# Order of the work inside one step of the banded attention stage: sinks, low parts, places, weight splits and a router turn

**Profiler page.** One profiled execution on the slowest core, in us unless ns is written; L12 is line 12 of the kernel. 1 busy time (PEld: TensorE's weight loads), 2 busy tenths in 40 slices (PEclk: granted clock), 3 DMA queues, 4 the chain that ended last, 5 costly groups with the idle time before them and its releaser, 6 DMA issues.

```text
span 2141.2 us, 37943 instructions
## 1 busy us (share of the span) xinstructions
PE 1998.4 (93%) x11351; PEld 1569.0 (73%) x11352; DVE 1570.3 (73%) x1958; ACT 1396.4 (65%) x1880; POOL 474.5 (22%) x625
## 2 busy tenths in 40 slices
PE   6989898978894999999999999999999999999994
PEld 4778777867783788877787777877776778676583
DVE  4566466656676799988897787887885788685596
ACT  4566667654422688887786676776785677574484
POOL 2222223545432111111111111111111111121013
PEclk9999999979995999999999999999999999999997
DMA  6101001121126899999999898998997899796695
GB/s 221 40 20 30 20 21 59 43 86 60 61 81 193 313 362 380 369 380 345 316 374 311 286 345 283 349 355 295 321 369 238 289 342 330 266 325 242 218 347 193
DMA packets 249636, 507.49 MB, mean 237 GB/s; under 512 B 44502, under 2 KB 61708, under 8 KB 249324
## 3 DMA queue, kind: packets, MB, share of 16 engines
q1 hardware_dynamic: 233948, 463.25, 60.9%
q0 software_dynamic: 15632, 43.53, 7.9%
HBM read 472.09 MB, written 38.55 MB: 238 GB/s over the span
## 4 chain that ended last, share of the span: by engine, by line
PE 80%; DVE 6%; SPq 5%; issue 3%; ACT 3%; DMA 2%; POOL 1%; ACTq 0%; DVEq 0%; POOLq 0%
PE bank L1100 30%; PE bank L1122 16%; PE bank L873 10%; PE bank L1134 7%; PE bank L1151 3%; SPq L509 3%; PE bank L973 2%; PE bank L954 2%; PE bank L901 2%; PE bank L1090 1%; PE bank L1068 1%; PE bank L1106 1%; SPq L520 1%; PE bank L943 1%; PE bank L927 1%
## 5 line engine op out<-in xcount | busy, mean ns | idle before, releaser
L1931 DVE TENSOR_TENSOR w_low<-gu_w,w_high 128x1024 fp32r<-128x1024 f32 x528 | 618.8, 1222 | 224.2 <-ACT w_high L1467 215.3
L1467 ACT CAST w_high<-gu_w 128x1024 fp32r<-128x1024 f32 x528 | 537.8, 1052 | 241.7 <-PE bank L1122 125.3
L1100 PE MATMUL bank<-w_high,x_high 128*128 128x512 f32 x1056 | 416.6, 394 | 2.2 <-DVE w_low L1931 2.2
L1100 PE MATMUL bank<-w_high,x_low 128*128 128x512 f32 x1056 | 414.3, 392 | 0.0
L1100 PE MATMUL bank<-w_low,x_high 128*128 128x512 f32 x1056 | 413.6, 392 | 0.0
L1931 DVE TENSOR_TENSOR w_low<-dn_w,w_high 128x1024 fp32r<-128x1024 f32 x264 | 315.6, 1227 | 24.1 <-ACT w_high L1467 19.3
L1467 ACT CAST w_high<-dn_w 128x1024 fp32r<-128x1024 f32 x264 | 270.1, 1050 | 24.8 <-PE bank L1100 19.5
L1100 PEld LDWEIGHTS bank<-w_high,x_high 128*128 128x128 f32 x1056 | 199.2, 189 | 45.5 <-DVE w_low L1931 2.9
L1100 PEld LDWEIGHTS bank<-w_high,x_low 128*128 128x128 f32 x1056 | 198.9, 188 | 42.7
L1100 PEld LDWEIGHTS bank<-w_low,x_high 128*128 128x128 f32 x1056 | 199.3, 189 | 41.8
L1122 PE MATMUL bank<-w_high,act_high 128*128 128x512 f32 x528 | 216.3, 410 | 0.0
(11 more groups left out here) (244 smaller groups left out, 3193.5 us busy)
## 6 DMA issues: line engine op xcount, KB each, us to landing
gu_w<-in_w_gate_up SPq DMA_DIRECT2D x528, 512.0 KB, 10.5
dn_w<-in_w_down SPq DMA_DIRECT2D x132, 1024.0 KB, 14.2
w_st<-in_w_in SPq DMA_DIRECT2D x14, 512.0 KB, 3.8
xt<-in_x SPq DMA_DIRECT2D x8, 512.0 KB, 9.9
wo_sb<-in_w_out SPq DMA_DIRECT2D x2, 2048.0 KB, 10.6
x<-in_x SPq DMA_DIRECT2D x8, 512.0 KB, 4.0
residual_rows<-x SPq DMA_DIRECT2D x8, 512.0 KB, 2.8
h_rows<-h SPq DMA_DIRECT2D x8, 512.0 KB, 2.9
```

The costliest lines, as they stand in the source:

```text
L1100: mm = pe.matmul(bank[:, 2 * h + g, :], a[:, k, :], b, start=False, stop=last)
L1467: act.copy(w_high[:, u % RING, :], src).then_inc(high_ready, 1)
L1931: dve.tensor_tensor(w_low[:, u % RING, :], raw, w_high[:, u % RING, :], ALU.subtract).then_inc(split_ready, 1)
```

**Starting point.**

| | us |
|---|---|
| median of 3 timed runs | 2144.29 (2141.59 to 2145.52) |
| span of the profiled execution | 2141.2 |
| TensorE busy in it (matmul) | 1998.4 (93%) |
| VectorE busy | 1570.3 (73%) |
| ScalarE busy | 1396.4 (65%) |
| GpSimd busy | 474.5 (22%) |

**Task.**

```python
h = rms_norm(x, attn_norm)
proj = h @ w_in + b_in                       # q/k/v of both head groups
sb = stick_breaking_attention(...)           # 8 heads of 64, 1024 tokens
s = q.k * scale + rel_bias                   # sliding window: 128 queries see 256 keys
p = softmax(concat([s, sink]), -1)[..., :-1] # one sink logit per head
sw = p @ v
mixed = concat([rms_norm(sb), rms_norm(sw)], -1)
x = x + mixed @ w_out + b_out
logits = rms_norm(x, ffn_norm) @ w_router + b_router      # 32 experts
top 4 per token, softmax of the four, rows sorted by expert
x = x + sum over the 4 experts of gate * ((clamped SwiGLU of gate_up) @ w_down)
out = rms_norm(x, final_norm)
```

**Patch.** Five calls change their place and one table changes; no instruction is added, none is taken away.

- Sinks (VectorE): from step 4t+4 to step 4t+3, and to the head of the step's work. ScalarE's exponential of them stays in step 4t+4 and is now the first piece in its `out_stage`.
- Split of the output weights: from two blocks in each of steps 2, 3, 5 and 6 to one or two blocks in steps 2 to 7, and behind the other pieces of a step instead of ahead of them.
- Low part of the mixed rows (VectorE): ahead of the places, which are in the same step for another tile; before, behind them.
- Second turn of the normed rows (TensorE): still in step 4t+17, but at the head of the step, ahead of a quarter of the output projection, instead of behind the values.
- ScalarE's copy of the first turn: from step 4t+17 to the end of step 4t+16.

```diff
@@ -48,7 +48,7 @@
 PARTS = (4, 2)
 BAND = NH // 2
 MIX_TURN = 2 * BAND
-WO_AT = {2: (0, 1), 3: (2, 3), 5: (4, 5), 6: (6, 7)}
+WO_AT = {2: (0,), 3: (1, 2), 4: (3,), 5: (4,), 6: (5, 6), 7: (7,)}
 LAST = BAND * (NT - 1) + 20
 
 
@@ -1005,6 +1005,9 @@
                 pe.transpose(bank[0:NE, 7, 2 * P:3 * P], gates[:, t, :], ident).then_inc(rank_ready, 1)
 
             def before_turn(step):
+                t = tile_at(step, 17)
+                if t is not None:
+                    turn_h2(t, 1)
                 t = tile_at(step, MIX_TURN)
                 if t is not None:
                     turn(("mix", t, 0))
@@ -1018,9 +1021,6 @@
                 t = tile_at(step, 16)
                 if t is not None:
                     turn_h2(t, 0)
-                t = tile_at(step, 17)
-                if t is not None:
-                    turn_h2(t, 1)
                 t = tile_at(step, 17)
                 if t is not None:
                     router(t)
@@ -1400,33 +1400,35 @@
                          ).then_inc(mix_high_ready, 1)
 
             def out_stage(step):
+                t = tile_at(step, BAND)
+                if t is not None:
+                    sink_term(t)
+                t = tile_at(step, 5)
+                if t is not None:
+                    mix_square(t, 0)
+                t = tile_at(step, 6)
+                if t is not None:
+                    mix_square(t, 1)
+                t = tile_at(step, MIX_TURN)
+                if t is not None:
+                    mix_high_part(t, 0)
+                    mix_high_part(t, 1)
+                t = tile_at(step, 14)
+                if t is not None:
+                    x2_square(t)
+                t = tile_at(step, 17)
+                if t is not None:
+                    h2_turned(t, 1)
+                t = tile_at(step, 18)
+                if t is not None:
+                    soft_gates(t)
                 for k in WO_AT.get(step, ()):
                     if k % 4 == 0:
                         act.wait_ge(d_wo[k // 4], 16)
                     act.copy(wo_high[:, k], wo_sb[k // 4][:, k % 4]).then_inc(wo_high_ready, 1)
-                t = tile_at(step, BAND)
-                if t is not None:
-                    sink_term(t)
-                t = tile_at(step, 5)
-                if t is not None:
-                    mix_square(t, 0)
-                t = tile_at(step, 6)
-                if t is not None:
-                    mix_square(t, 1)
-                t = tile_at(step, MIX_TURN)
-                if t is not None:
-                    mix_high_part(t, 0)
-                    mix_high_part(t, 1)
-                t = tile_at(step, 14)
-                if t is not None:
-                    x2_square(t)
-                t = tile_at(step, 17)
+                t = tile_at(step, 16)
                 if t is not None:
                     h2_turned(t, 0)
-                    h2_turned(t, 1)
-                t = tile_at(step, 18)
-                if t is not None:
-                    soft_gates(t)
 
             for u in range(SB, NU):
                 weights(u)
@@ -1808,39 +1810,39 @@
             def out_stage(step):
                 if step == 0:
                     keep_out(SB // 2 - 1)
+                t = tile_at(step, BAND - 1)
+                if t is not None:
+                    sw_sinks(t)
+                t = tile_at(step, 5)
+                if t is not None:
+                    sw_rows(t)
+                t = tile_at(step, 6)
+                if t is not None:
+                    mix_variance(t, 0)
+                    mix_variance(t, 1)
+                t = tile_at(step, 7)
+                if t is not None:
+                    mix_rows(t, 0)
+                    mix_rows(t, 1)
+                t = tile_at(step, MIX_TURN)
+                if t is not None:
+                    mix_low_part(t, 0)
+                    mix_low_part(t, 1)
+                t = tile_at(step, 20)
+                if t is not None:
+                    places(t)
+                t = tile_at(step, 13)
+                if t is not None:
+                    residual(t)
+                t = tile_at(step, 14)
+                if t is not None:
+                    x2_variance(t)
+                t = tile_at(step, 15)
+                if t is not None:
+                    normed(t)
                 for k in WO_AT.get(step, ()):
                     dve.wait_ge(wo_high_ready, k + 1)
                     dve.tensor_tensor(wo_low[:, k], wo_sb[k // 4][:, k % 4], wo_high[:, k], ALU.subtract).then_inc(wo_split, 1)
-                t = tile_at(step, 20)
-                if t is not None:
-                    places(t)
-                t = tile_at(step, BAND)
-                if t is not None:
-                    sw_sinks(t)
-                t = tile_at(step, 5)
-                if t is not None:
-                    sw_rows(t)
-                t = tile_at(step, 6)
-                if t is not None:
-                    mix_variance(t, 0)
-                    mix_variance(t, 1)
-                t = tile_at(step, 7)
-                if t is not None:
-                    mix_rows(t, 0)
-                    mix_rows(t, 1)
-                t = tile_at(step, MIX_TURN)
-                if t is not None:
-                    mix_low_part(t, 0)
-                    mix_low_part(t, 1)
-                t = tile_at(step, 13)
-                if t is not None:
-                    residual(t)
-                t = tile_at(step, 14)
-                if t is not None:
-                    x2_variance(t)
-                t = tile_at(step, 15)
-                if t is not None:
-                    normed(t)
                 t = tile_at(step, 18)
                 if t is not None:
                     routing(t)
```

More of the change, by code:

```diff
@@ L1402, in out_stage @@
             def out_stage(step):
[L1403 to L1406, removed]
                 t = tile_at(step, BAND)
@@ L1424, in out_stage @@
                 if t is not None:
-                    h2_turned(t, 0)
                     h2_turned(t, 1)
@@ L1429, in out_stage @@
                     soft_gates(t)
+                for k in WO_AT.get(step, ()):
+                    if k % 4 == 0:
+                        act.wait_ge(d_wo[k // 4], 16)
+                    act.copy(wo_high[:, k], wo_sb[k // 4][:, k % 4]).then_inc(wo_high_ready, 1)
+                t = tile_at(step, 16)
+                if t is not None:
+                    h2_turned(t, 0)
             for u in range(SB, NU):
@@ L1810, in out_stage @@
                     keep_out(SB // 2 - 1)
-                for k in WO_AT.get(step, ()):
-                    dve.wait_ge(wo_high_ready, k + 1)
-                    dve.tensor_tensor(wo_low[:, k], wo_sb[k // 4][:, k % 4], wo_high[:, k], ALU.subtract).then_inc(wo_split, 1)
-                t = tile_at(step, 20)
-                if t is not None:
-                    places(t)
-                t = tile_at(step, BAND)
+                t = tile_at(step, BAND - 1)
                 if t is not None:
@@ L1843, in out_stage @@
                     normed(t)
+                for k in WO_AT.get(step, ()):
+                    dve.wait_ge(wo_high_ready, k + 1)
+                    dve.tensor_tensor(wo_low[:, k], wo_sb[k // 4][:, k % 4], wo_high[:, k], ALU.subtract).then_inc(wo_split, 1)
                 t = tile_at(step, 18)
```

**Predicted.** The prediction took TensorE to bound the banded stage, losing time by waits in program order. Its terms, 12.7 + 3 + 7 + 2 - 7.5 - 2, gave 15 us gained, so 2129 us, range 2117 to 2139.

**Outcome.** New time over old: 0.9957, so close to no change.

| | before | after |
|---|---|---|
| median of 4 runs, us | 2144.58 (2141.59 to 2145.52) | 2134.45 (2134.41 to 2134.48) |
| ratio | | 0.9957, 95% interval 0.9945 to 0.9970 |
| span of the profiled execution, us | 2141.2 | 2132.6 |
| mean granted clock of TensorE | 0.965 | 0.968 |

The account below looks back on a forecast made before the run.

Parts of the forecast that it names:

- The chain over sinks, high part and low part: Banded stage: TensorE's five waits before turning the next weights, 12.7 us in all, would nearly all go.
- The router's second turn ahead of a quarter: Banded stage, TensorE: moving this turn ahead hides most of another 5.4 us of waiting, perhaps 3 us.
- the turn could block the quarter: Head of a step: turn blocks the quarter behind ScalarE's copy; with late-record waits over 5 us per tile, about 2147 us.
- The output weights last in a step: First steps of the banded stage: putting the output weights last in a step gains about 2 us.
- The clock: TensorE behind the five removed waits: a higher granted clock gains an estimated 1.5 us each, 7 us.
- GpSimd's late queries: Later places delay records, their DMA and query split; three tiles give back about 2.5 us each, 7.5, plus 2 of clock.

**Why the direction was right and the gain was smaller than forecast.**

The main cause of the 10.1 us is VectorE's order. With the sinks a step sooner and the low part of the mixed rows ahead of the places, and nothing else, the kernel took 2132.6 us against 2144.3 before, ratio 0.9948 (0.9932 to 0.9965), while the whole change took 2134.45 (0.9957). With the sinks moved alone it took 2138.1 against 2143.4. Measured inside the banded stage of one trace each, from its start to the turn of the last tile's gates, VectorE's order alone brought 7.2 us and the whole change 9.6. What kept the gain at 10 us is a new wait of TensorE in each of three tiles, for queries that GpSimd splits late: with GpSimd's records written a step later on top of the change, it took 2120.8 us, and the same edit without the change took 2142.2 against 2143.4, ratio 0.9995 (0.9985 to 1.0004), which is no difference.

The forecast's sum had 24.7 us gained and 9.5 given back, 15.2 in all. In the traces the changed kernel gained 22.8 us with the records out of the way, and the records took 13.2 of it back, which leaves 9.6. So 3.7 of the 5.6 missing us are in the giving back, and 1.9 in the gains.

- **The chain over sinks, high part and low part, to vanish nearly whole (12.7 us).** Right. TensorE's wait for the low part fell to 2.4 us. Where three waits of 3.4 us stood, with a stretch at the low clock behind them, the distance from the start of the scores ahead of the wait to that of the next scores fell from 11.5 to 6.5, from 11.4 to 6.2 and from 11.4 to 6.1 us in the traces. Each is 5.0 to 5.3 us, where the forecast counted 3.4 for the wait and 1.5 for the clock.
- **The router's second turn ahead of a quarter, to save 3 us.** Half. Alone it took 2141.6 us against 2144.3, and its trace has 3.6 us less between the first and the fourth tile and 2.2 us more in the last four. There no attention is left to cover ScalarE's copy of 0.59 us and the turn of 0.66 us that now come ahead of the quarter and so ahead of the residual. The forecast named that the turn could block the quarter, but put no such term in the sum. The whole change shows the same 2.3 us in the last four tiles.
- **The output weights last in a step, about 2 us.** Too low. Alone 2140.6 us against 2144.3, and 2.7 us up to the first tile's gates. With the other parts this stretch fell by 7.3 us: the waits for the first two low parts, 2.89 and 1.29 us with the weights alone, are 1.98 and 0.40 us there, and TensorE's busy time over the same products is 2.1 us less (76.8 instead of 78.9).
- **The clock, 7 us for five waits.** Right in kind. TensorE's busy time over the same products of the whole stage fell from 199.4 us to 190.6 with the records out of the way, 8.7 us, and to 195.7 in the changed kernel, 3.6 us net, where the forecast had 7 and a net 5. The wait of 1.29 us had no stretch at the low clock behind it, the one of 3.4 us had it in all three cycles. The granted clock between the first and the fourth tile was 0.90 before, 0.94 after, and 1.00 only with the records later.
- **GpSimd's late queries, to give back 7.5 us and 2 of the clock.** This is the step that was mis-sized. The cause and the place were right, but taking the waits away brought 13.7 us in time and 13.2 us in the traces, where the forecast had 9.5. The larger part of the miss is the clock: of the 13.2 us, 8.1 were idle time of TensorE, and 5.1 were busy time over the same products (71.9 to 66.8 us), where the forecast had 2. Behind each of the three new waits TensorE ran at the low clock, as behind the three old ones. The waits themselves were 2.94, 2.92 and 3.62 us, 9.5 in all; once they were gone, 1.3 us of other idle time stood in their place. Their 2 us beyond the forecast are the landing of the record DMAs: GpSimd waited 1.54, 1.72 and 2.42 us behind the last of them, where it had waited 1.22, 1.23 and 1.23 us in the kernel before, and the forecast took this as fixed. Why the landing took longer isn't shown.

The forecast told the delay as a shift within one tile. In fact it closes a loop: queries, scores, VectorE's work of the next steps, low part, places, four record DMAs, their landing, queries. In the changed kernel a tile took 27.3 to 27.7 us between the gates of the first four; with the records out of the loop 22.3 to 23.7; before, 28.5 to 29.6. One turn of this loop can be read in the chain that ended last of the changed kernel, from the late scores of one tile at 529.97 us to those of the next at 557.28 (start, length, what):

```profile
529.97 0.71 PE bank L916 x4
530.68 4.34 PE bank L973 x12
...
541.89 1.27 DVE h L1752
...
544.18 1.19 DVE mix_low L1807 x2
548.21 0.73 issue
548.94 1.04 POOL slot_rows L637
...
551.56 0.96 POOL slot_rows L637
552.52 0.30 issue
552.83 2.62 DMA slot_rows<-record,slot_row
555.50 0.39 POOL q_sw L696
...
556.42 0.73 POOL q_sw L699
557.28 0.71 PE bank L916 x4
558.00 4.34 PE bank L973 x12
```

Between the low part's end and the first record DMA stand the places. From the start of the last record DMA's issue to the query split it takes 2.62 us here, and 2.44 and 3.32 us in the other two tiles. The Trainium skill, DMA: Bandwidth & Descriptors, section Anatomy of one DMA — SWDGE (gpsimd) path, puts a fixed cost of about 2 us on such a DMA, most of it until the write is confirmed; the trace is a little above that, and the cost is not constant in it. The quarter behind the wait takes 4.34 us instead of the 2.77 us of one at full clock. The windows view of the same trace (TensorE's busy time stands behind the window's length, its granted clock third from the end) has the low one of the two levels there, 0.50, which is 1.2 GHz:

```profile
558.50:561.50 3.00, 3.00 (x8) 2.31 (x7) 2.69 (x18) 1.30 (x5) 2.36 (x5) 0.50 0.00 0
```

The Trainium skill, TensorE: Matmul & The Clock Gate, section HAM oscillation — how this bites in real kernels, tells of a loop whose wait in every turn, of some 3 to 5 us there, brings TensorE back at the low clock each time; the trace agrees, with waits of 2.92 to 3.62 us and the low clock behind each of them, a mean of 0.94 with these waits and 1.00 without.

The parts don't add up: up to the fourth tile the trace has 8.0 us less for sinks and low part alone and 12.0 for all parts, and between the first and the fourth tile 7.2 for sinks and low part alone but 4.6 for all. The traces show what the 2.6 us between the last two are. With sinks and low part alone TensorE waited 2.09, 2.51 and 2.23 us for GpSimd's queries in the three tiles, and the low clock came behind the second of these waits only; with all parts it waited 2.94, 2.92 and 3.62 us and the low clock came behind each. That is 0.9 us of idle time and 1.7 us of busy time (70.2 against 71.9). The likely reason for the longer waits is that a sooner router brings TensorE only sooner to the same wait; the changed kernel with the router's turn put back wasn't run, so this stays argued. The medians, 2132.6 for sinks and low part and 2134.45 for everything, come from different comparisons, and their intervals overlap.

**What to carry to other kernels.**

When a call moves ahead on an in-order engine, list what now comes later behind it and follow that to the end, other engines and DMAs included, until it either has slack or comes back to the engine that you wanted to free; if it comes back, it is a loop, and its cost returns in every tile. Price a wait that a change makes with the same clock term as a wait that it removes: here each kind had the low clock behind it. An order that is good while another stage still fills the gaps can be bad in the last tiles, where a short copy and a turn ahead of a long product lengthen the chain. Moves that each take away one of two waits in a row have to be tried together as well as alone.

**What the runs showed of the hardware that was not expected.**

A wait of TensorE costs clearly more than its length. Taking three waits of 9.5 us in all away gave 13.2 us by the marks, and TensorE's busy time in the whole program, over the same computation, went from 1995.3 to 1989.5 us, 5.1 us of it between the first and the fourth tile. The price isn't a fixed one either: with the sinks moved alone, waits of 2.46 us had the low clock behind them in all three tiles, and with sinks and low part moved, of waits of 2.09, 2.51 and 2.23 us only the second had it.

The landing of the four small record DMAs sets GpSimd's idle time and isn't constant. In the kernel before GpSimd waited 1.22, 1.23 and 1.23 us beyond the end of its last issue, in the changed kernel 1.54, 1.72 and 2.42 us. With the records a step later it waited 3.34 us in one tile, in this row of its timeline, and TensorE hardly waited for it (1.8 us for queries in the whole stage, 1.5 of them in the first steps):

```profile
530.01 0.41 POOL L696 CAST q_sw<-qk_sw 64x256 fp32r<-64x256 f32 x1 [3.34 <-DMA slot_rows<-record,slot_row]
```
